# Routing in three batches inside the mixing stage, with the router on unscaled rows and the expert rows kept in the weights' column order

**Profile.** The page is one execution under the profiler, slowest core; times in us unless marked ns, Lnnn a source line. Parts: engine busy times, 40 slices in busy tenths (PEclk is TensorE's granted clock), DMA queues, the critical chain, the costliest instruction groups (busy, mean ns, idle before and its releaser), DMA issues. The chain is left out here.

```text
span 1859.1 us, 32463 instructions
## 1 busy us (share of the span) xinstructions
PE 1724.3 (93%) x10647; PEld 1539.3 (83%) x10648; DVE 1126.6 (61%) x1816; ACT 1029.4 (55%) x1630; POOL 364.3 (20%) x446
## 2 busy tenths in 40 slices
PE   6999996799999969999809999999999999999997
PEld 5999995698888868888708888888888888888886
DVE  4565653777777763233536775989758566554561
ACT  3577765777767751111124665878657565544551
POOL 1000001122222221000352222212222222222221
PEclk9999997899999969999859999999999999999999
DMA  8444445444444347556257977999969878675651
GB/s 293 164 165 190 157 157 149 148 145 147 145 142 145 126 147 228 194 181 208 109 149 267 362 275 266 363 381 386 358 203 338 276 259 285 231 246 197 209 162 29
DMA packets 117432, 398.69 MB, mean 214 GB/s; under 512 B 18104, under 2 KB 44176, under 8 KB 92784
## 3 DMA queue, kind: packets, MB, share of 16 engines
q1 hardware_dynamic: 100296, 355.00, 52.0%
q0 software_dynamic: 16960, 42.92, 9.4%
q10 hardware_dynamic: 120, 0.03, 0.0%
HBM read 311.59 MB, written 95.99 MB: 219 GB/s over the span
## 5 line engine op out<-in xcount | busy, mean ns | idle before, releaser
L2296 DVE TENSOR_TENSOR ring_w_lo<-ring_raw,ring_w_hi 128x1024 fp32r<-128x1024 f32 x380 | 447.3, 1218 | 105.8 <-ACT ring_w_hi L2247 105.6
L2247 ACT CAST ring_w_hi<-ring_raw 128x1024 fp32r<-128x1024 f32 x372 | 372.6, 1050 | 14.3 <-PE moe_G_ps L2369 9.9
L2365 PE MATMUL moe_U_ps<-ring_w_hi,moe_x_hi 128*128 128x256 f32 x752 | 215.4, 286 | 0.0
L2369 PE MATMUL moe_U_ps<-ring_w_hi,moe_x_lo 128*128 128x256 f32 x752 | 211.9, 282 | 0.0
L2368 PE MATMUL moe_U_ps<-ring_w_lo,moe_x_hi 128*128 128x256 f32 x752 | 211.8, 282 | 0.0
L1340 PE MATMUL J_ps<-h_area,w_hi 128*128 128x256 f32 x512 | 153.1, 299 | 4.0 <-DVE h_area L906 2.6
L2365 PE MATMUL moe_G_ps<-ring_w_hi,moe_x_hi 128*128 128x512 f32 x376 | 149.6, 398 | 2.4 <-DVE moe_x_lo L2301 2.4
L2365 PE MATMUL moe_Y_ps<-ring_w_hi,moe_h_hi 128*128 128x512 f32 x376 | 151.9, 404 | 0.0
L2369 PE MATMUL moe_Y_ps<-ring_w_hi,moe_h_lo 128*128 128x512 f32 x376 | 149.8, 398 | 0.0
L2368 PE MATMUL moe_G_ps<-ring_w_lo,moe_x_hi 128*128 128x512 f32 x376 | 149.3, 397 | 0.0
L2369 PE MATMUL moe_G_ps<-ring_w_hi,moe_x_lo 128*128 128x512 f32 x376 | 149.2, 397 | 0.0
(11 more groups left out here) (313 smaller groups left out, 4144.7 us busy)
## 6 DMA issues: line engine op xcount, KB each, us to landing
ring_raw<-in_w_gate SPq DMA_DIRECT2D x64, 1024.0 KB, 7.5
ring_raw<-in_w_up SPq DMA_DIRECT2D x64, 1024.0 KB, 7.5
ring_raw<-in_w_down SPq DMA_DIRECT2D x64, 1024.0 KB, 9.5
x_in<-in_x SPq DMA_DIRECT2D x16, 512.0 KB, 3.9
s_h_hi<-h_area SPq DMA_DIRECT2D x16, 512.0 KB, 2.7
s_h_lo<-h_area SPq DMA_DIRECT2D x16, 512.0 KB, 3.6
h_area<-s_h_hi SPq DMA_DIRECT2D x16, 512.0 KB, 5.5
h_area<-s_h_lo SPq DMA_DIRECT2D x16, 512.0 KB, 6.3
```

What stands on the lines that cost most here:

```text
L2247: nc.scalar.copy(w_hi[:, n, :], raw[:, n, :]).then_inc(w_hi_ready, 1)
L2296: nc.vector.tensor_tensor(w_lo[:, n, :], raw[:, n, :], w_hi[:, n, :], ALU.subtract).then_inc(w_ready, 1)
L2365: leading = nc.tensor.matmul(out, hi, w_hi[:, slot, cols], start=first, stop=False)
L2369: return nc.tensor.matmul(out, lo, w_hi[:, slot, cols], start=False, stop=last)
```

**Old kernel.**

- time, median of three runs (lowest, highest): 1859.91 us (1855.04, 1862.21)
- time of the profiled execution: 1860.72 us
- its span: 1859.1 us
- mean granted TensorE clock: 0.961
- PE, DVE, ACT, POOL busy, share of the span: 93%, 61%, 55%, 20%
- 705 to 905 (mixing): PE busy, clock, DMA share: 198.24 of 200.00 us, 0.99, 0.57
- 905 to 932 (last tiles): PE busy, clock, DMA share: 19.32 of 27.00 us, 0.75, 0.16
- 932 to 976 (routing stage): PE busy, clock, DMA share: 2.03 of 44.00 us, 0.50, 0.57
- 976 to the end (experts): PE busy, clock, DMA share: 868.33 of 883.00 us, 0.99, 0.76

**Task.**

```python
x = x + mixed @ w_out
h2 = rmsnorm(x, ln2)
g_prob = softmax(h2 @ w_group + b_group)             # 4 groups, the best one is taken
g_p, g_idx = top_k(g_prob, 1)
e_logits = (h2 @ w_er + b_er)[g_idx]                 # 8 experts of that group
e_p, e_idx = top_k(softmax(e_logits), 2)
gate = g_p * e_p / sum(e_p)
# per expert e, over the rows that chose it:
h = silu(xblk @ w_gate[e]) * (xblk @ w_up[e])
y[token] += gate * (h @ w_down[e])
x = x + y
```

**Modification.** The first 8 tiles, the next 5 and the last 3 are routed as three batches, all in the mixing stage; the routing stage is gone. The h2 row is first written without its norm factor (the router works on it, and the factor is put on the 36 logits); ScalarE scales the row afterwards, and its store comes a step later. VectorE writes the row in permuted column order, so that the transposes of the expert stage read contiguous columns; the same is done for the expert's hidden row. The first expert's weights are loaded during tiles 9 to 14, and ten instead of four of their twelve blocks get their low part before the expert stage begins. The prefix and the totals of a batch have PSUM space of their own, and some small VectorE steps are merged.

```diff
-EARLY = 12
+EARLY, SECOND = 8, 5
-AHEAD, IN_MIX = 6, 12
-FIRST_SPLIT = 4
+FIRST_SPLIT = 10
...
 # stage_mix
+        early = RouteBatch(nc, ctx, routing, keep, prefix_bank, 0, EARLY, "early")
+        second = RouteBatch(nc, ctx, routing, keep, prefix_bank, EARLY, SECOND, "second")
+        late = RouteBatch(nc, ctx, routing, keep, prefix_bank, EARLY + SECOND, NT - EARLY - SECOND, "late")
...
+        def routing_steps(s):
+            if not isinstance(s.t, int):
+                return []
+            return [(batch, s.t - batch.end - 1) for batch in (early, second)]
...
 # SyncE, per tile
+                if isinstance(t, int) and EARLY < t <= EARLY + PIECES // 2:
+                    sp.wait_ge(w_ready, 2 * MC)
+                    load_pair(sp, io, ring, 0, 2 * (t - EARLY - 1))
+                if following:
+                    wait(sp, h2_ready, t)
+                    sp.dma_start(scr["h2"][bass.ds((t - 1) * P, P), :], h2[1 - par][:, :]).then_inc(stored[1 - par], 16)
...
 # GpSimd, per tile, then after the last
-                if routing_step(s) == 2:
-                    early.scatter(pool, scr, 0, 0, AHEAD)
+                for batch, phase in routing_steps(s):
+                    if batch is early and phase in (1, 2):
+                        batch.scatter(pool, scr, phase - 1)
+                    if batch is second and phase == 1:
+                        batch.scatter(pool, scr, 0)
+                        batch.scatter(pool, scr, 1)
-            early.scatter(pool, scr, 0, AHEAD, IN_MIX)
+            for k in range(2):
+                late.scatter(pool, scr, k)
+            pool.wait_ge(routing.listed, 32 * NT)
+            load_list(nc, scr, ring, 0)
...
 # ScalarE
+            def high_w(n):
+                act.wait_ge(ring.raw_in[n // 2], 16)
+                act.wait_ge(lru_mm, NT)
+                nc.scalar.copy(ring.w_hi[:, n, :], ring.raw[:, n, :]).then_inc(ring.w_hi_ready, 1)
+            def scale_h2(t, par):
+                wait(act, rstd, t + 1)
+                nc.scalar.activation(h2[par][:, :], h2[par][:, :], ACT.Copy, scale=x_scale[par][:, 0:1]).then_inc(h2_ready, 1)
...
+            high_w(0)
+            late.exp_groups(act)
+            for n in range(1, 5):
+                high_w(n)
+            late.exp_ratio(act)
+            scale_h2(NT - 1, 1)
+            for n in range(5, PIECES):
+                high_w(n)
...
 # VectorE, per tile, then after the last
-                    nc.vector.scalar_tensor_tensor(h2[par][:, :], x2[par][:, :], x_scale[:, 0:1], ln2_row[:, :],
-                                                   ALU.mult, ALU.mult).then_inc(h2_ready, 1)
+                    natural = "t (p a) -> t p a"
+                    nc.vector.tensor_tensor(h2[par][:, :].rearrange("t (a p) -> t p a", p=P),
+                                            x2[par][:, :].rearrange(natural, p=P),
+                                            ln2_row[:, :].rearrange(natural, p=P), ALU.mult).then_inc(u_ready, 1)
...
+                    nc.vector.scalar_tensor_tensor(keep["logits"][:, bass.ds((t - 1) * NR, NR)], R_ps[:, :],
+                                                   x_scale[1 - par][:, 0:1], r_bias[:, :],
+                                                   ALU.mult, ALU.add).then_inc(logits_ready, 1)
...
+            dve.wait_ge(logits_ready, NT)
+            late.choose_group(dve)
+            for k in range(2):
+                late.choose_expert(dve, k)
+            late.mark(dve)
+            late.weigh(dve)
+            late.place_rows(dve)
...
 # TensorE: the transposes wait for the unscaled row
-                    wait(pe, h2_ready, t)
+                    wait(pe, u_ready, t)
...
-def stage_route(nc, io, scr, keep, routing, early, ring):
...
 # stage_experts
-                nc.vector.tensor_tensor(h_row[:, cols], silu[:, cols], U_ps[half][:, :], ALU.mult).then_inc(h_ready, 1)
+                nc.vector.tensor_tensor(h_row[:, cols].rearrange("t (k p) -> t p k", k=2),
+                                        silu[:, cols].rearrange("t (p k) -> t p k", k=2),
+                                        U_ps[half][:, :].rearrange("t (p k) -> t p k", k=2), ALU.mult).then_inc(h_ready, 1)
...
-                    last = nc.tensor.transpose(X_ps[:, c, :], x_rows[:, block + first:block + 4 * P:4], ident[:, :])
+                    last = nc.tensor.transpose(X_ps[:, c, :], x_rows[:, c * P:(c + 1) * P], ident[:, :])
```

More of the change, by code:

```diff
@@ L1539, with __init__ @@
 class RouteBatch:
-    def __init__(self, nc, ctx, routing, keep, t0, n, name):
+    def __init__(self, nc, ctx, routing, keep, prefix_bank, t0, n, name):
         def sb(part, shape, dt=F32):
@@ L1550, in __init__ @@
         self.nc, self.routing, self.keep, self.t0, self.n = nc, routing, keep, t0, n
+        self.end = t0 + n
         self.g_max = sb("g_max", [P, n])
@@ L1571, in __init__ @@
         self.row = sb("row", [P, n])
-        self.prefix_ps = ctx.enter_context(nc.psum_tensor(name + "_prefix_ps", [P, n * NE], F32))
+        self.prefix_ps, self.totals_ps = (prefix_bank[:, i * EARLY * NE:i * EARLY * NE + n * NE] for i in range(2))
         self.keep_set = sem("keep_set")
@@ L1590, in set_keeps, with scatter @@
         self.nc.gpsimd.memset(self.keeps[:, :, 0], 0.0).then_inc(self.keep_set, 1)
-    def scatter(self, pool, scr, k, first=0, end=None):
+    def scatter(self, pool, scr, k):
         r = self.routing
@@ L1596, in scatter @@
         pool.wait_ge(self.rows_ready, k + 1)
-        for t in range(self.t0 + first, self.t0 + (self.n if end is None else end)):
+        for t in range(self.t0, self.end):
             self.nc.gpsimd.indirect_dma_start(
@@ L1752, in stage_mix @@
         h2 = [sb(f"h2{i}", [P, D]) for i in range(2)]
+        ident = sb("ident", [P, P])
+        ln2_row = sb("ln2_row", [P, D])
+        r_bias = sb("r_bias", [P, NR])
+        router = sb("router", [P, DC, NR])
         h2T = sb("h2T", [P, DC, P])
@@ L1756, in stage_mix @@
         x_sum = sb("x_sum", [P, 1])
-        x_scale = sb("x_scale", [P, 1])
+        x_scale = [sb(f"x_scale{i}", [P, 1]) for i in range(2)]
+        count = sb("count", [P, NE])
         A_ps = ctx.enter_context(nc.psum_tensor("mix_A_ps", [P, D], F32))
@@ L1842, in _ @@
             nc.gpsimd.dma_start(r_bias[:, NG:NR], io["b_expert_router"].to_broadcast([P, NE])).then_inc(consts, 16)
-            nc.gpsimd.dma_start(router[:, :, 0:NG], io["w_group"].rearrange("(c p) g -> p c g", p=P)).then_inc(consts, 16)
+            nc.gpsimd.dma_start(router[:, :, 0:NG], io["w_group"].rearrange("(p c) g -> p c g", p=P)).then_inc(consts, 16)
             for g in range(NG):
                 nc.gpsimd.dma_start(router[:, :, NG + g * EPG:NG + (g + 1) * EPG],
-                             io["w_expert_router"][g, :, :].rearrange("(c p) e -> p c e", p=P)).then_inc(consts, 16)
+                             io["w_expert_router"][g, :, :].rearrange("(p c) e -> p c e", p=P)).then_inc(consts, 16)
             nc.gpsimd.memset(routing.ones[:, :], 1.0).then_inc(routing.ones_set, 1)
-            early.set_keeps(pool)
+            for batch in (early, second, late):
+                batch.set_keeps(pool)
             def tile_step(s, proj, before):
-                if routing_step(s) == 2:
-                    early.scatter(pool, scr, 0, 0, AHEAD)
                 if proj:
-                    norm_root(nc, pool, x_scale[:, :], keep["minus_half"][:, 0:1], mean, rstd, s.t)
+                    norm_root(nc, pool, x_scale[s.parity][:, :], keep["minus_half"][:, 0:1], mean, rstd, s.t)
+                for batch, phase in routing_steps(s):
[4 more added lines that the diff above has]
+                        batch.scatter(pool, scr, 1)
             schedule(pool, tile_step)
-            early.scatter(pool, scr, 0, AHEAD, IN_MIX)
+            for k in range(2):
+                late.scatter(pool, scr, k)
+            pool.wait_ge(routing.listed, 32 * NT)
+            load_list(nc, scr, ring, 0)
         @block.scalar
@@ L1864, in _ @@
                 nc.scalar.copy(w_hi[:, n, :], w_out_raw[:, n, :]).then_inc(w_hi_ready, 1)
+            def high_w(n):
[5 more added lines that the diff above has]
+                nc.scalar.activation(h2[par][:, :], h2[par][:, :], ACT.Copy, scale=x_scale[par][:, 0:1]).then_inc(h2_ready, 1)
             def tile_step(s, proj, before):
                 t, par = s.t, s.parity
+                for batch, phase in routing_steps(s):
+                    if phase == 1:
+                        batch.exp_ratio(act)
                 if before:
@@ L1871, in tile_step @@
                     nc.scalar.copy(h2T[:, :, :], T_ps[:, :, :]).then_inc(h2T_ready, 1)
[L1872 to L1875, removed]
+                    if proj:
+                        scale_h2(t - 1, 1 - par)
+                for batch, phase in routing_steps(s):
+                    if phase == 0:
+                        batch.exp_groups(act)
                 if proj:
@@ L1899, in tile_step @@
```

(73 more changed lines are left out.)

108 lines of the change are left out of this document (14 added, 94 removed).

**Estimate beforehand.** GpSimd's scatters bound the routing, while TensorE does nothing useful. Rows at 936.5, six scatters until 944.5 and landing 4.8 give list load at 949.4 against 965.30: 16 us gained, carried unchanged, so 1844 us, range 1835 to 1854.

**After the run.** The edit saved 0.87% of the run time.

The changed kernel takes 1844.72 us (median; 1841.40 to 1846.82) against 1859.91 us (1855.04 to 1862.64): the ratio is 0.9913, with a 95% interval of 0.9897 to 0.9930. The forecast was 1844 us. The profiled execution took 1844.72 us; its span is 1843.1 us, 16.0 us less than before.

What follows compares the result with a forecast made beforehand.

Steps and rivals of the forecast that it cites:

- GpSimd sets the end of the routing: Between last router product and first expert product: GpSimd's twenty scatters (933.62 to 960.46), their 4.84 us landing, list load at 965.30.
- The list load was put at 949.4: End of routing: rows at 936.5, six scatters until 944.5, landing 4.8, so list load at 949.4 against 965.30.
- Thirteen tiles are scattered under the matmuls: Mixing stage: thirteen of sixteen tiles placed and scattered under its matmuls, leaving six scatters.
- The scatter term: GpSimd after the last row numbers: six scatters from 936.5 until 944.5, from a pace of 1.34 us each.
- row-number and landing terms: Behind the last logits: 11 us of routing to the rows; after the scatters, 4.8 us until they have landed.
- a tie on VectorE: Rival chain on VectorE: ten weight splits of 1.16 us from 937.5 end at 949.1, against list load at 949.4; no chance given.
- The norm factor leaves the last tile's path, about 2 us: Last mixing tile: router takes unscaled rows, so square, mean, root and wait leave the path, about 2 us.
- the 3.3 us forecast for the last logits: End of the mixing stage: last logits at about 925.5 instead of 928.77.
- the hoped-for higher clock in the last tile: Last mixing tile: TensorE's shorter pause may keep its clock up for transposes and router products; no separate size given.
- The gain is carried unchanged: From list load through gather and transposes to the expert stage: the 16 us gain stays whole.
- The expert stage should not move, strided transposes are no prize: Expert stage: no change, as eight strided transposes take 1.04 us of weight load against 1.02 us for contiguous ones.
- The strongest way to the other side: Mixing stage: permuting product or weight loads hold up six tiles by some 3 us each, giving 1862 us; slower overall 0.05.

**Why the prediction was right in its time, and where its terms were not.**

**The main cause.** The change took the time from 1859.91 to 1844.72 us mainly because sixteen of GpSimd's 32 scatters now run under the mixing stage's matmuls, from 851.6 to 875.0, where the kernel before issued its first at 910.45 and its last twenty between 933.62 and 960.46. Behind the last logits, 36.53 us until the list load became 24.00. With those sixteen held back behind the last tile, and all else of the change kept, the kernel took 1859.11 us, a ratio of 0.9990 (0.9975 to 1.0004) to the kernel before; with eight held back it took 1849.26 us. The exact return to the old time is partly chance, as six scatters of the kernel before ran during its last projection and none did in that run.

**"GpSimd sets the end of the routing" held.** The prediction read from the trace that scatters, then their landing, then the list load are the chain between the last logits and the first expert product. In the changed kernel that chain begins at the last row numbers of VectorE: GpSimd idled 3.35 us for them before its last six scatters.

**The list load was put at 949.4 and came at 950.13, with luck.** In the profiled execution the mixing stage began 2.53 us later than before, which is spread. Counted from the first mixing product, the list load was put 16 us sooner than in the kernel before and came 17.7 us sooner, as 3.9 us in the mixing stage were not in the sum. Behind the last logits the sum had 11 us until the row numbers, 8.0 for the scatters and 4.8 for their landing, 23.8 in all; measured were 9.5, 12.3 and 2.15, which is 24.0.

**"Thirteen tiles are scattered under the matmuls" was true of eight.** The ten scatters of the second batch had their row numbers by 914.1 but began at 919.91, behind the last projection, because GpSimd first does the last tile's norm factor. They ended at 932.3, while VectorE was still routing the last tiles, so nothing was lost by it.

**The scatter term was mis-sized, and the row-number and landing terms made up for it.** Six scatters were to take 8.0 us at 1.34 each, the mean of twenty in the kernel before; measured were 12.3 us (935.65 to 947.99). While VectorE made its low parts of the weights, a scatter took 1.97 us and 0.3 us of pause instead of 0.96 and 0.3. The mean had hidden this in the trace of the kernel before: two of its twenty scatters ran beside four such low parts and took 1.77 and 1.96 us, nearly all others 0.96. With four low parts made there instead of ten, the scatters went back to 0.96 us as soon as VectorE was done, and the kernel took 1840.70 us, ratio 0.9886 (0.9869 to 0.9903). So the ten were not only a tie on VectorE, as the prediction had them; they slowed the chain that sets the end, by 3.2 us in the trace. The Trainium skill, "GPSIMD Engine Reference", "Specifications", says that GpSimd shares its SBUF interface with VectorE and contends with VectorE instructions that have two SBUF inputs. The trace agrees for long instructions: the low part is raw minus high, two SBUF inputs, and scatters beside it took 1.97 us against 0.96, while scatters beside VectorE's sums of 1.23 to 1.28 us with one input in PSUM stayed at 0.96 us. Beside the short routing steps, two SBUF inputs among them, they stayed there too. The slowdown does not take hold at once in every run: with eight or sixteen scatters held back, the first scatter wholly beside the low parts took 1.12 and 0.96 us, and the next four 1.96 to 1.97 us.

**The landing took 2.15 us instead of 4.8.** No run was made for it alone, but the traces show when scatters land late. In the kernel before, the first expert's weights were in flight from 932.5 to 958.8, and the scatters issued in that time landed 4.9 to 9.9 us after their start, the last one, issued just behind it, 5.5 us. In the changed kernel the weights had landed by 900.1, and the scatters from 919.91 on landed after 2.6 to 3.8 us. With the weight loads put behind the last tile, in flight until 938.6, the scatters issued from 916.8 to 936.0 landed after 4.7 to 8.8 us and the last two, issued later, after 3.1 and 3.7 us.

**"The norm factor leaves the last tile's path, about 2 us" held for the tail, and missed the mixing stage.** With the router back on scaled rows the last logits came 2.0 us later behind the last projection; the time was 1849.60 us. Of the 3.3 us forecast for the last logits only 1.3 came behind the last projection, as the permuting product takes 0.7 us longer and the hoped-for higher clock in the last tile did not come: the last transposes took 1.97 us for eight in both kernels, at a granted clock of 0.50, the level of 1.2 GHz. The other 3.7 us of that run are in the mixing stage, mostly where TensorE waited 1.6 and 1.1 us for a batch's marks. So the unscaled rows seem to pay a second time, since VectorE gets to the routing steps sooner; that was not tried apart.

**"The gain is carried unchanged" was off by 1.5 us.** The list load came 15.2 us sooner, the first expert product 13.7 us (966.30 against 979.96). The stretch from list load to the first expert transposes is 11.76 us against 10.24. One of two stage changes is gone, as the prediction had it, but the one that is left takes longer: from the list load to the first instruction of the expert stage it is 4.35 us in all seven traces of the changed kernel and its edits, 3.05 us before. What takes longer there was not tried.

**Missing in the sum: 3.9 us in the mixing stage.** TensorE's wait of 1.0 us between prefix and totals of a batch, and the granted clock of 0.83 (between the levels of 2.4 and 1.2 GHz) in the projection behind it, are gone, as the two have their own PSUM columns; they were 2.4 of the 3.9 us. By the Trainium skill, "TensorE: Matmul & The Clock Gate", Part 1, idle time of the engine is what lets its clock fall; the stretch of 0.98 us of idle time and the drop behind it in the kernel before agree. That the wait alone brought the clock down is not shown: with the router on scaled rows TensorE waited 1.6 and 1.1 us in two tiles, and the granted clock stayed at 1.00 behind both.

**"The expert stage should not move, strided transposes are no prize" was nearly right, for a wrong reason.** The expert stage took 881.2 us instead of 883.6. The prediction compared the lengths of two chains of eight weight loads, 1.04 and 1.02 us, and took strided and contiguous loads for equal; but the contiguous chain in the mixing stage holds a first step of 0.23 us, where the others are 0.11. In the expert stage the transposes' start-to-start distances add up to about 50 us before and 46 us after, and a single weight load went from 210 to 142 ns. Part of it is taken back where an expert has one tile: such a tile took 18.55 us instead of 18.42. VectorE's permuted write of the hidden row, 621 instead of 420 ns, is the likely reason, and with the old order put back the tile took 18.47 us. With the old column order everywhere the kernel took 1844.92 us, ratio 0.9917 (0.9900 to 0.9933), no difference that these runs resolve. TensorE's weight loads for the hidden row's transposes idled 8.6 us in all, 4.8 of them on VectorE's write, and 0.8 us before; whether that wait is the whole of it was not tried apart. The Trainium skill, "SBUF — State Buffer", "Door 1", states 16-byte lines in SBUF, that each access which crosses into a new line pays a penalty, and that fp32 can be strided by 4 for free. At a stride of 4 fp32 each element lies in a line of its own: the weight loads agree with the penalty, 210 ns against 142 ns contiguous, and at that stride not with "for free".

**"The strongest way to the other side" did not happen.** The prediction gave a small chance to mixing tiles held up by some 3 us each, by the permuting product or the weight loads. The permuting product on VectorE did grow from 1.29 to 2.03 us per mixing tile, and the weight loads did share the queues, but in steady tiles the mixing stage kept its pace of 13.6 us; loading the weights behind the last tile instead gave 1843.58 us, no difference. TensorE sets the pace there, and VectorE has the time.

**What to carry to other kernels.**

Behind the last matmul of a stage, count the small serial instructions of the slowest engine first: holding sixteen of them back from under the matmuls cost 14.4 of the 15.2 us gained, and putting the weight load late nothing measurable. Look at such instructions one by one and not only at their mean: the slow ones in the trace before were the warning. When work of another engine is moved beside such a chain because that engine is idle there, look whether the two slow each other: VectorE's subtractions of two SBUF tiles beside GpSimd's scatters cost 3 us of the 16. And compare start-to-start distances, not busy times, when a pipelined engine's instructions are judged, and look what the reordering costs the engine that writes.

**What the runs showed of the hardware that had not been expected.**

- A scatter of GpSimd (an indirect transfer of 128 entries) took 0.96 us, and 1.97 us beside VectorE's subtraction of two SBUF operands; beside VectorE's small routing steps, and beside its sums of 1.23 to 1.28 us with one input in PSUM, it stayed at 0.96 us. The permuting product of 2.07 us, again two SBUF operands, stretched one to 2.69 us.
- While the first expert's six weight transfers of 1 MB were in flight, a scatter landed 4.9 to 9.9 us after its start in the kernel before; with none in flight, 2.6 to 3.8 us in the changed one.
- A VectorE product of 1024 fp32 per partition took 1.22 to 1.29 us with contiguous operands and 2.03 us with an inner output stride of 128 elements; one of 256 elements, with reads from PSUM and SBUF, 0.42 us and, with an inner output stride of 128, 0.62 us.
- In the kernel before, a wait of 1.0 us of TensorE inside a stage was followed by a projection at a granted clock of 0.83, which took 6.98 instead of 5.58 us. In the trace with the router on scaled rows, waits of 1.6 and 1.1 us left the granted clock at 1.00, and the projection behind the second took 5.57 us.
